# Waiting once per Strassen step for both halves of the operand splits, with products, splits and sums reordered

## What was changed

GpSimd signals a pair's low parts once, after the second half, and not after each (its count per pair falls from 3 to 2). A step waits for both halves of the left and of the right low parts before its first product. Products 2 and 3, and the places of their sums in Z, change places. On ScalarE and VectorE the split of up column 4d+5 comes ahead of the work for step 4d+1. At the end of a layer VectorE does the split of column 28 ahead of the last sums and those of 30 and 31 after them. Lines that only carry the new count are left out:

```diff
@@ numbers of the splits
-    return J_MLP + 4 + 12 * d + (0, 5, 8, 11)[r]
+    return J_MLP + 4 + 12 * d + (0, 3, 8, 11)[r]
...
-    return J_MLP + 4 + 12 * (n // 4) + (1, 3, 6, 9)[n % 4]
+    return J_MLP + 4 + 12 * (n // 4) + (1, 4, 6, 9)[n % 4]
...
-PRODUCTS = ((A11, B11), (A12, B21), (A22, T4), (S4, B22), (S1, T1), (S2, T2), (S3, T3))
+PRODUCTS = ((A11, B11), (A12, B21), (S4, B22), (A22, T4), (S1, T1), (S2, T2), (S3, T3))
...
@@ TensorE, strassen_step
-                pe.wait_ge(sem.u_pool, N_POOL * l + 3 * p + 2)
-                pe.wait_ge(sem.w_lo, NSPLIT * l + step_number(n) + 1)
+                pe.wait_ge(sem.u_pool, N_POOL * l + 2 * p + 2)
+                pe.wait_ge(sem.w_lo, NSPLIT * l + step_number(n) + 2)
                 for q, (left, right) in enumerate(PRODUCTS):
                     if i == 0:
                         product_bank_free(d, sweep, q)
-                    if q == 2:
-                        pe.wait_ge(sem.w_lo, NSPLIT * l + step_number(n) + 2)
-                    if q == 3:
-                        pe.wait_ge(sem.u_pool, N_POOL * l + 3 * p + 3)
...
@@ ScalarE, depth group d (c is 4d+4)
                 pair_hi(2 * d + 1)
+                up_hi(act, l, c + 1)
                 step_hi(act, l, 4 * d + 1)
                 pair_hi_sums(2 * d + 1)
-                up_hi(act, l, c + 1)
                 unit_done(c)
...
@@ VectorE, depth group d
                 step_lo_sums(dve, l, 4 * d)
+                up_lo(dve, l, 4 * d + 5)
                 step_sums(dve, l, 4 * d + 1)
                 step_lo(dve, l, 4 * d + 1)
                 step_lo_sums(dve, l, 4 * d + 1)
-                up_lo(dve, l, 4 * d + 5)
...
@@ VectorE, end of a layer
+            up_lo(dve, l, F_PLAIN + 4)
             dve.wait_ge(sem.z_sum, z_count(l, NST - 1, 1, 6))
...
-            up_lo(dve, l, F_PLAIN + 4)
             dve_link(plus(6, 5))
             up_lo(dve, l, F_PLAIN + 5)
-            dve_link(plus(2, 6))
-            up_lo(dve, l, F_PLAIN + 6)
+            dve_link(plus(3, 6))
             dve_link(plus(4, 6))
-            up_lo(dve, l, F_PLAIN + 7)
+            for f in range(F_PLAIN + 6, NF):
+                up_lo(dve, l, f)
...
@@ GpSimd, pair p
                 for n, cols_ in enumerate((slice(0, 768), slice(768, 1792))):
                     pool.wait_ge(sem.u_act, N_ACT * l + 5 * p + 4 + n)
-                    nc.gpsimd.tensor_tensor(U_LO[p % 3][:, cols_], U_ALL[p % 3][:, cols_], U_HI[p % 3][:, cols_].bitcast(F32),
-                                            ALU.subtract).then_inc(sem.u_pool, 1)
+                    last = nc.gpsimd.tensor_tensor(U_LO[p % 3][:, cols_], U_ALL[p % 3][:, cols_], U_HI[p % 3][:, cols_].bitcast(F32),
+                                                   ALU.subtract)
+                last.then_inc(sem.u_pool, 1)
```

More of the change, by code:

```diff
@@ L57 @@
 F_PLAIN = 2 * NPAIR
-N_ACT, N_POOL = 5 * NPAIR + NF - F_PLAIN, 3 * NPAIR + NF - F_PLAIN
+N_ACT, N_POOL = 5 * NPAIR + NF - F_PLAIN, 2 * NPAIR + NF - F_PLAIN
 J_LATE, J_DOWN = J_MLP + 4 + 12 * NST, J_MLP + 8 + 12 * NST
@@ L287, in build @@
         quarter = lambda t, half: Y[:, 2 * t:2 * t + 2, 512 * half:512 * half + 512]
-        Z = [carve(A0, 2, 512), quarter(0, 0), quarter(1, 0), quarter(0, 1), quarter(1, 1), carve(A0 + 1024, 2, 512), carve(A0 + 2048, 2, 512)]
+        Z = [carve(A0, 2, 512), quarter(0, 0), quarter(0, 1), quarter(1, 0), quarter(1, 1), carve(A0 + 1024, 2, 512), carve(A0 + 2048, 2, 512)]
         HL_IN = [carve(17408, KD, SEQ), parts("HL_IN", at_BIG + 4 * 17408, KD, SEQ)]
@@ L2151, in two_pe @@
             for i in range(FG):
-                pe.wait_ge(sem.u_pool, N_POOL * l + 3 * NPAIR + i + 1)
+                pe.wait_ge(sem.u_pool, N_POOL * l + 2 * NPAIR + i + 1)
                 w = down_right(i, 0)
@@ L2304, in unit_done @@
                 if f >= F_PLAIN + 2:
-                    act.wait_ge(sem.u_pool, N_POOL * l + 3 * NPAIR + f - F_PLAIN - 1)
+                    act.wait_ge(sem.u_pool, N_POOL * l + 2 * NPAIR + f - F_PLAIN - 1)
                 nc.scalar.activation(r, ps[UP_BANK[f]][:], ACT.Relu).then_inc(sem.u_act, 1)
@@ L2314, in unit_done @@
                 if p >= 2:
-                    act.wait_ge(sem.u_pool, N_POOL * l + 3 * (p - 2) + 1)
+                    act.wait_ge(sem.u_pool, N_POOL * l + 2 * (p - 2) + 1)
                 if p >= 3:
@@ L2326, in pair_hi_sums @@
             def pair_hi_sums(p):
-                act.wait_ge(sem.u_pool, N_POOL * l + 3 * p + 1)
+                act.wait_ge(sem.u_pool, N_POOL * l + 2 * p + 1)
                 nc.scalar.activation(U_HI[p % 3][:, 768:1792], U_ALL[p % 3][:, 768:1792], ACT.Copy).then_inc(sem.u_act, 1)
@@ L2598, in two_dve @@
             plus(1, 0)
-            plus(3, 4)
+            plus(2, 4)
             dve_link(plus(5, 0))
-            plus(3, 5)
-            up_lo(dve, l, F_PLAIN + 4)
+            plus(2, 5)
             dve_link(plus(6, 5))
             up_lo(dve, l, F_PLAIN + 5)
-            dve_link(plus(2, 6))
-            up_lo(dve, l, F_PLAIN + 6)
+            dve_link(plus(3, 6))
             dve_link(plus(4, 6))
-            up_lo(dve, l, F_PLAIN + 7)
+            for f in range(F_PLAIN + 6, NF):
+                up_lo(dve, l, f)
             for i in range(8):
@@ L2708, in two_pool @@
                 nc.gpsimd.tensor_tensor(part(S4), part(A12), part(S2), ALU.subtract).then_inc(sem.u_pool, 1)
-                pool.wait_ge(sem.u_pool, N_POOL * l + 3 * p + 1)
+                pool.wait_ge(sem.u_pool, N_POOL * l + 2 * p + 1)
                 for n, cols_ in enumerate((slice(0, 768), slice(768, 1792))):
                     pool.wait_ge(sem.u_act, N_ACT * l + 5 * p + 4 + n)
-                    nc.gpsimd.tensor_tensor(U_LO[p % 3][:, cols_], U_ALL[p % 3][:, cols_], U_HI[p % 3][:, cols_].bitcast(F32),
-                                            ALU.subtract).then_inc(sem.u_pool, 1)
+                    last = nc.gpsimd.tensor_tensor(U_LO[p % 3][:, cols_], U_ALL[p % 3][:, cols_], U_HI[p % 3][:, cols_].bitcast(F32),
+                                                   ALU.subtract)
+                last.then_inc(sem.u_pool, 1)
             for f in range(F_PLAIN, NF):
```

## The program it belongs to

```python
D_MODEL, SEQ = 1024, 512        # D_FF = 4 * D_MODEL
...
    for l in range(DEPTH_2):
        ...
        h = _rms_norm_2(x, g_pre_mlp[l])
        y = jnp.square(jax.nn.relu(h @ w_up[l])) @ w_down[l]
        x = x + _rms_norm_2(y, g_post_mlp[l])
```

## Where the time went without the edit

| what | value |
|---|---|
| median of 3 runs | 1705.67 us |
| the profiled execution's own time | 1705.67 us |
| its span | 1703.7 us |
| TensorE matmul busy | 1647.6 us (97%) |
| VectorE busy | 1114.0 us (65%) |
| ScalarE busy | 714.2 us (42%) |
| GpSimd busy | 576.8 us (34%) |
| chain that ended last | TensorE 78%, VectorE 12%, GpSimd 4% |

### Its profile

How to read it: one execution, slowest core, us unless ns; L and a number is a source line. 1 busy time by engine, 2 the same in 40 slices (tenths; PEclk the granted TensorE clock), 3 DMA queues, 4 the chain that set the end, 5 groups by cost and what they waited for, 6 DMA issues and landing times.

```text
span 1703.7 us, 25404 instructions
## 1 busy us (share of the span) xinstructions
PE 1647.6 (97%) x9563; PEld 1280.2 (75%) x9563; DVE 1114.0 (65%) x1955; ACT 714.2 (42%) x1426; POOL 576.8 (34%) x594
## 2 busy tenths in 40 slices
PE   7988999999999999999999999999999999999997
PEld 4455547478785668888888878887667888888886
DVE  6999756345237665777778654533774587777854
ACT  4233342243226654444444334233664454444322
POOL 1010001231205563544445624110564454444460
PEclk9999999999999999999999999999999999999999
DMA  6314230045211003333333313622000333333321
GB/s 195 69 25 94 56 123 1 22 117 173 76 50 51 2 1 100 95 102 101 100 100 100 95 45 112 185 63 99 2 2 1 99 112 100 99 100 101 100 98 50
DMA packets 195019, 136.91 MB, mean 80 GB/s; under 512 B 34487, under 2 KB 176562, under 8 KB 194898
## 3 DMA queue, kind: packets, MB, share of 16 engines
q1 hardware_dynamic: 188604, 128.07, 25.7%
q10 hardware_dynamic: 6294, 7.22, 1.8%
HBM read 131.00 MB, written 2.10 MB: 78 GB/s over the span
## 4 chain that ended last, share of the span: by engine, by line
PE 78%; DVE 12%; POOL 4%; issue 2%; DMA 2%; ACT 2%; ACTq 0%; POOLq 0%; DVEq 0%; SPq 0%
PE ps L563 14%; PE ps L564 14%; PE ps L565 14%; PE ps L2119 4%; PE ps L2120 4%; PE ps L2121 4%; PE ps L1999 4%; PE ps L2015 4%; PE ps L2030 3%; PE ps L1199 3%; POOL U_LO L2712 1%; DMA WR<-in_cmp_w_v 1%; PE ps L1107 1%; PE ps L605 1%; PE ps L1887 1%
## 5 line engine op out<-in xcount | busy, mean ns | idle before, releaser
L565 PE MATMUL ps<-HT_R,WR_R 128*128 128x512 f32 (+1 forms) x832 | 313.1, 376 | 0.0
L565 PEld LDWEIGHTS ps<-HT_R,WR_R 128*128 128x128 f32 x832 | 156.8, 189 | 31.7
L563 PE MATMUL ps<-HT_R,UP_HI 128*128 128x512 f32 x448 | 177.3, 396 | 0.0
L564 PE MATMUL ps<-HL_MLP,UP_HI 128*128 128x512 f32 x448 | 177.0, 395 | 0.0
L485 DVE TENSOR_TENSOR WR_R<-WR,UP_HI 128x1024 fp32r<-128x1024 f32 x56 | 100.0, 1785 | 103.1 <-ACT UP_HI L479 103.1
L2191 ACT ACTIVATE BIG<-ps 64x512 f32<-64x512 f32 (+3 forms) x124 | 71.7, 580 | 180.4 <-PE ps L565 161.0
L2516 DVE CUSTOM_DVE_ANT_0 ps<-ps,tri 128x512 f32<-128x512 f32 (+1 forms) x192 | 93.1, 503 | 58.6 <-PE ps L1999 57.9
L2686 POOL TENSOR_SCALAR BIG<-BIG,rg,gate 128x512 f32<-128x512 f32 (+3 forms) x128 | 76.6, 611 | 151.9 <-DVE rg L2532 151.6
L2291 ACT ACTIVATE BIG<-ps,mn 128x512 f32<-128x512 f32 (+1 forms) x192 | 100.3, 528 | 60.9 <-DVE mn L2516 53.9
L2712 POOL TENSOR_TENSOR U_LO<-BIG,U_HI 128x768 fp32r<-128x768 f32 (+1 forms) x48 | 120.5, 2531 | 1.9
L893 PE MATMUL ps<-WR,HT 128*128 128x512 f32 (+1 forms) x256 | 112.7, 590 | 1.2 <-ACT BIG L1676 1.2
(11 more groups left out here) (398 smaller groups left out, 4279.1 us busy)
## 6 DMA issues: line engine op xcount, KB each, us to landing
WR<-in_w_up SPq DMA_DIRECT2D x64, 512.0 KB, 4.0
WR<-in_w_down SPq DMA_DIRECT2D x96, 256.0 KB, 3.2
WR<-in_w_in SPq DMA_DIRECT2D x36, 512.0 KB, 5.4
WR<-in_w_out SPq DMA_DIRECT2D x6, 2048.0 KB, 7.8
WR<-in_w_in SPq DMA_DIRECT2D x5, 2048.0 KB, 8.4
WR<-in_w_down SPq DMA_DIRECT2D x16, 512.0 KB, 3.7
WR<-in_cmp_w_k SPq DMA_DIRECT2D x2, 2048.0 KB, 8.8
WR<-in_cmp_w_v SPq DMA_DIRECT2D x2, 2048.0 KB, 8.3
```

The lines of the kernel that those rows point to most:

```text
L563: nc.tensor.matmul(out_, w[0], x[0], start=start, stop=False)
L564: nc.tensor.matmul(out_, w[0], x[1], start=False, stop=False)
L565: return nc.tensor.matmul(out_, w[1], x[0], start=False, stop=stop)
```

## A guess before measuring

TensorE was taken to set the time in the MLP. Five groups of 2.6 us plus 2 give 15 per layer, twice 15 = 30, less 3 for faster GpSimd: +27 us, 1732.5 us, between 1719 and 1743.

## Measured

Slower: a run takes 3.8% more time than it did.

The changed kernel took 1772.76 us (median of 4 runs, 1768.89 to 1783.68) against 1707.79 us for the kernel before (median of 4). The ratio is 1.0377, with a 95% interval of 1.0306 to 1.0447: slower by 3.8%, some 65 us, where 27 were forecast. The profiled execution took 1772.09 us, with a span of 1770.0 us and a mean granted clock of 0.979; the span of before was 1703.7 us at 0.993.

A forecast was written before the change was run, and what follows sets the result against it.

The forecast's parts named there:

- Nothing at the end of the layer is on TensorE's path.: End of each MLP layer: the reordered splits and sums there do not hold up TensorE, so they add 0 us.
- The sum was made of stops, each at its own length.: Both MLP layers: five groups of 2.6 us plus 2 us, 15 per layer, twice 15 = 30, less 3: +27 us.
- The early waits move a wait three products ahead, and cost where U_LO is late by then; 1 us in the second group.: Step starts: waits come about 2.2 us earlier; second group's step at about 752.9 meets U_LO at 753.83, costing 1 us.
- The up column's copy and split, ahead of the step's sums, push back the copy of the pair's sums and with it U_LO; 2.6 us per group.: Five depth groups per layer: wide U_LO ready at 755.1 to 756.7, a stop of 2.2 to 3.8 us, say 2.6.
- The first group loses 2 us more than before.: First depth group of each layer: three products done after the wait ending at 712.60 rather than before, 2 us lost.
- GpSimd gets faster while VectorE idles: 3 us back.: GpSimd in the MLP: runs faster while VectorE idles, taking some 3 us off the 30 us total.
- TensorE waits in the MLP only for U_LO, twice per layer.: MLP of both layers: TensorE waits only for GpSimd's low parts of left operands, twice per layer, in step (0,0,1).

## Looking back

### Why the prediction was wrong

The kernel became 65 us slower, where 27 were forecast with 1743 us as the upper end. The main cause of the measured outcome is that the early wait and the new order together use up one slack: the 1.3 us by which U_LO, GpSimd's low parts of a pair, came early enough in five depth groups of each layer. TensorE now stops 2.96 us in each of these and 4.96 us in the first group, 35.1 us more than before in all; nine of these twelve stops are followed by matmuls at half clock. With the early waits alone the kernel took 1722.51 us, with the new order alone 1721.01 us, and with the whole change but the old order at the end of a layer 1755.56 us, against 1705.62 us before: 16.9, 15.4 and 49.9 us more. The exchange of products 2 and 3 was not run alone, but no wait is put down to it.

Two steps of the prediction failed: it put the end of a layer at nothing, and its sum had no term for the clock.

- *Nothing at the end of the layer is on TensorE's path.* This step failed. The split of up column 28, moved ahead of the last sums, made VectorE wait 6.47 us for that column's copy; the sums came later, and column 29's split, which stands behind them, came too late: a stop of 3.36 us in each layer, 6.7 us. With that order alone put back the stop was gone, and the two MLP stretches were 10.7 us shorter.
- *The sum was made of stops, each at its own length.* This is the largest miss. The clock is not mentioned, and no reason is given for leaving it out. TensorE is busy 19.6 us longer in the two MLP stretches with the same matmuls, its granted clock at 0.97 in place of 1.00. With the stops filled by matmuls whose stationary operand is zero, the clock there was 1.00 and the stretches were 16.5 us shorter. Before the change, stops of 1.31 and 0.91 us in the first group had left the clock at 1.00.
- *The early waits move a wait three products ahead, and cost where U_LO is late by then; 1 us in the second group.* This held. The early waits alone made stops of 0.80 us.
- *The up column's copy and split, ahead of the step's sums, push back the copy of the pair's sums and with it U_LO; 2.6 us per group.* The mechanism held, every link of it stands in the trace. The stops measured 2.96 us, 29.6 in ten where 26 had been forecast. VectorE's sums of the step took 3.7 us (from 752.35 to 756.02) where 2.4 had been counted.
- *The first group loses 2 us more than before.* It lost 2.7 (4.96 against 1.31 + 0.91), and the stop was ended by VectorE's split of the step's sums, not by GpSimd.
- *GpSimd gets faster while VectorE idles: 3 us back.* GpSimd's second half of U_LO took 2.44 us in the second group, where 3.39 had been measured before and 2.7 counted, so some 0.3 us per stop did come back. It did not make the stops shorter than forecast, as VectorE's longer sums outweighed it; and GpSimd still waited 2.86 us for the rounded sums (U_HI).
- *TensorE waits in the MLP only for U_LO, twice per layer.* The reading missed a wait of 0.9 us per layer for the split of w_down. It is the same after the change.

The stops grew by 41.8 us where 27 were forecast: of the 15 us between, 6.7 are the end of the layer, 5 the longer stops in the steps, and 3 the gain that was taken off. The clock adds 19.6 us in the MLP stretches. Some 5 us more, in the attention stretch between them (369.49 against 364.18 us), are not shown to come from the change.

### What to carry to other kernels

Price a wait by its slack: for each thing that is waited for, the time it is ready against the time it is wanted. Two changes that each move less than the slack, or little more, can be cheap alone and dear together, since the slack is spent once; so sum what they move first and take the slack off after.

In an engine that works in order, put first what is wanted first, and when something is moved ahead, look at what then stands behind its wait. And on a TensorE that is nearly always busy, a stop can cost more than its length: here 46 us of stops in the two MLP stretches went with 19.6 us of slower matmuls. So read the granted clock after the stop.

### What the runs showed of the hardware

Equal stops were not followed by equal losses. In the first layer of the kernel after, the stops of 2.96 to 2.97 us that end at 760.64 and 900.44 were followed by a granted clock of 1.00, those that end at 806.23, 853.34 and 946.03 by 0.50 for some microseconds, with the same sequence of work ahead of each. In the second layer four of the five were followed by half clock. What decides it stays open. Here is the stretch behind the one at 806.23:

```profile
804.00:806.00 2.00, 0.00 (x0) 0.00 (x0) 2.00 (x1) 1.69 (x5) 2.00 (x1) 1.00 0.56 171
806.00:808.00 2.00, 1.77 (x11) 1.77 (x12) 1.93 (x4) 0.32 (x1) 0.18 (x1) 0.76 0.27 91
808.00:810.00 2.00, 2.00 (x11) 2.00 (x10) 1.70 (x4) 1.68 (x2) 0.00 (x0) 0.50 0.00 0
810.00:812.00 2.00, 2.00 (x16) 2.00 (x16) 1.87 (x4) 0.00 (x0) 0.00 (x0) 0.88 0.00 0
```

The clock was still 1.00 all through this stop and fell only after the work had begun again (1.00 from 806 to 807 us, 0.53 from 807 to 808). Matmuls whose stationary operand is zero, in the stop, were enough to hold it at 1.00 in both MLP stretches of the run with the stops filled.
